# The decay gates of the gated-linear-attention layer, worked out in pairs of heads

**Trace summary.** The page is one execution under the profiler, slowest core; times in us unless marked ns, Lnnn a source line. Parts: engine busy times, 40 slices in busy tenths (PEclk is TensorE's granted clock), DMA queues, the critical chain, the costliest instruction groups (busy, mean ns, idle before and its releaser), DMA issues.

```text
span 2643.9 us, 49449 instructions
## 1 busy us (share of the span) xinstructions
PE 2579.3 (98%) x21576; PEld 2260.9 (86%) x21576; DVE 1408.4 (53%) x2134; ACT 1018.9 (39%) x1524; POOL 301.5 (11%) x303
## 2 busy tenths in 40 slices
PE   8998899999999999999999999999999999999998
PEld 6678898777778777899999999987867889999998
DVE  5757676545465664465554354366456345433434
ACT  4334255433254452444233243344343234422323
POOL 0210003100000020141200020132101002000001
PEclk9999999999999999999999999999999999999999
DMA  5213122222332343222233334322254333333332
GB/s 171 73 50 115 41 65 66 73 65 73 103 105 78 107 139 88 84 69 73 74 91 92 91 95 138 88 73 80 73 176 136 96 96 118 91 89 96 89 96 81
DMA packets 428863, 244.31 MB, mean 92 GB/s; under 512 B 11814, under 2 KB 420893, under 8 KB 428128
## 3 DMA queue, kind: packets, MB, share of 16 engines
q1 hardware_dynamic: 428648, 241.15, 31.7%
HBM read 220.85 MB, written 21.10 MB: 92 GB/s over the span
## 4 chain that ended last, share of the span: by engine, by line
PE 80%; DVE 3%; ACT 2%; issue 1%; DMA 1%; POOL 0%; SPq 0%; DVEq 0%; ACTq 0%; POOLq 0%
PE ps L610 71%; PE ps L1292 1%; PE ps L1849 1%; PE ps L2605 1%; PE ps L2621 1%; PE ps L2620 1%; PE ps L2624 1%; PE ps L1833 1%; PE ps L1822 0%; DVE w_lo L532 0%; ACT w_hi L526 0%; DMA ds_states<-state_dn 0%; ACT window_a_scores L1923 0%; PE ps L2788 0%; PE ps L2600 0%
## 5 line engine op out<-in xcount | busy, mean ns | idle before, releaser
L526 ACT ACTIVATE w_hi<-w_raw 128x1024 fp32r<-128x1024 f32 x384 | 406.3, 1059 | 1152.2 <-PE ps L610 1148.8
L610 PE MATMUL ps<-act_hi,w_hi 128*128 128x260 f32 (+1 forms) x2688 | 746.1, 332 | 10.9 <-DVE w_lo L532 8.8
L610 PE MATMUL ps<-act_hi,w_lo 128*128 128x260 f32 (+1 forms) x2688 | 720.0, 322 | 0.0
L610 PE MATMUL ps<-act_lo,w_hi 128*128 128x260 f32 (+1 forms) x2688 | 718.2, 322 | 0.0
L532 DVE TENSOR_TENSOR w_lo<-w_raw,w_hi 128x1024 fp32r<-128x1024 f32 x384 | 477.9, 1244 | 164.1 <-ACT w_hi L526 163.8
L610 PEld LDWEIGHTS ps<-act_hi,w_hi 128*128 128x128 f32 x2688 | 448.2, 190 | 67.8 <-issue 15.2
L610 PEld LDWEIGHTS ps<-act_hi,w_lo 128*128 128x128 f32 x2688 | 448.0, 190 | 41.1
L610 PEld LDWEIGHTS ps<-act_lo,w_hi 128*128 128x128 f32 x2688 | 448.5, 190 | 35.9 <-issue 1.0
L842 DVE TENSOR_TENSOR x<-x,ps 128x512 f32<-128x512 f32 (+1 forms) x160 | 110.5, 691 | 296.2 <-PE ps L610 295.8
L610 PE MATMUL ps<-op_hi_b,w_hi 128*128 128x260 f32 x1280 | 260.8, 285 | 1.1 <-DVE w_lo L532 1.1
L610 PE MATMUL ps<-op_hi_a,w_hi 128*128 128x512 f32 x640 | 261.3, 408 | 0.3 <-DVE op_lo_a L819 0.3
(11 more groups left out here) (583 smaller groups left out, 2524.3 us busy)
## 6 DMA issues: line engine op xcount, KB each, us to landing
w_raw<-mlp_w_up SPq DMA_DIRECT2D x128, 512.0 KB, 4.1
w_raw<-mlp_w_down SPq DMA_DIRECT2D x128, 512.0 KB, 3.8
w_raw<-gla_w_in SPq DMA_DIRECT2D x48, 512.0 KB, 3.8
w_raw<-even_w_in SPq DMA_DIRECT2D x44, 512.0 KB, 3.8
w_raw<-even_w_out SPq DMA_DIRECT2D x16, 512.0 KB, 4.1
w_raw<-gla_w_out SPq DMA_DIRECT2D x16, 512.0 KB, 3.9
x_store_b<-x SPq DMA_DIRECT2D x2, 2080.0 KB, 10.2
x<-x_store_b SPq DMA_DIRECT2D x2, 2080.0 KB, 9.0
```

Of the source, the lines that this page charges most:

```text
L526: c.nc.scalar.activation(c.w_hi[:, slot], c.w_raw[:, slot], ACT.Copy).then_inc(c.hi_done, 1)
L610: last = t.matmul(c.ps[:, bank + i, 0:half.width], w[:, slot, k, :], x[:, k, half.cols(i)], start=(k == 0 and n == 0), stop=(k == KT - 1 a ...
```

**Old kernel.**

- median of 3 runs: 2647.42 us (2647.22 to 2652.25)
- profiled execution, span: 2643.9 us
- TensorE matmuls busy: 2579.3 us, 98% of the span
- VectorE / ScalarE busy: 1408.4 us, 53% / 1018.9 us, 39%
- chain that ended last: 80% TensorE, 71% in line 610
- TensorE's waits for `w_lo`, whole span: 9.9 us in 4 waits, longest 4.4 us
- from one product taken to the next, undisturbed, first half (1018.11 to 1023.69 us): 5.58 us
- the same, second half (1634.10 to 1639.87 us): 5.77 us
- gates in the trace: first half 982 to 1006 us, second half 1599 to 1623 us

**Task.**

```python
glog = jax.nn.log_sigmoid((gdown @ w_gate_up + b_gate).astype(f32)) / GLA_TAU
...
G = jnp.cumsum(gi, axis=2)        # in chunks of 64 tokens
```

**Patch.** The gate tile and the tile of exponentials hold all four heads instead of two. VectorE takes the four heads' sums out of PSUM one by one, but -|y| and the last subtraction are one instruction for two heads; the four scans stay. ScalarE's exponentials and logarithms are one instruction for two heads, and their order is Exp, Exp, Ln, Ln instead of Exp, Ln four times over. The steps are laid out anew: [9, 4, 4, 6, 3, 3] dense steps instead of [9, 4, 4, 4, 4, 4], the same sum. In the second half TensorE's products for heads 2 and 3 come one step earlier.

```diff
--- before.py
+++ after.py
@@ -2366,21 +2366,21 @@
         self.c, self.half, self.need, self.logs = c, half, need, logs
         n = half.n
         self.wg = area("gate_up", [P, P])
-        self.y, self.t1, self.mask = area("gate", [P, 2, n]), area("gate_exp", [P, 2, n]), area("chunk_mask", [P, n])
+        self.y, self.t1 = area("gate", [P, HEADS, n]), area("gate_exp", [P, HEADS, n])
+        self.mask = area("chunk_mask", [P, n])
         hs = range(HEADS)
         turn = half.index
         self.T = Turn(c.marks("gg_by_tensor", " ".join(f"p{h}" for h in hs)), turn)
-        self.S = Turn(c.marks("gg_by_scalar", " ".join(f"e{h} l{h}" for h in hs)), turn)
-        self.V = Turn(c.marks("gg_by_vector", "y0 low0 y1 low1 min0 sum0 y2 low2 min1 sum1 y3 low3 min2 sum2 min3 sum3"),
-                      turn)
+        self.S = Turn(c.marks("gg_by_scalar", "exp0 exp1 log0 log1"), turn)
+        self.V = Turn(c.marks("gg_by_vector", "y0 y1 low0 y2 y3 low1 min0 sum0 sum1 min1 sum2 sum3"), turn)
         self.G = Turn(c.marks("gg_by_gpsimd", "mask0 mask1"), turn)
         self.loaded, self.copied = c.sem("gg_loaded"), c.sem("gg_rows_copied")
-        self.paces = [9] + [4] * (HEADS + 1)
+        self.paces = [9, 4, 4, 6, 3, 3]
 
     def over(self, eng):
         eng.wait_ge(*self.V.at("sum3"))
         eng.wait_ge(*self.T.at("p3"))
-        eng.wait_ge(*self.S.at("l3"))
+        eng.wait_ge(*self.S.at("log1"))
 
     def before(self, eng):
         c = self.c
@@ -2427,23 +2427,30 @@
                                               c.proj[half.name][part, G_D, half.cols(i)], start=True, stop=True)
                     if i == half.pieces - 1:
                         last.then_inc(*self.T(f"p{h}"))
-            for _ in range(at_once):
-                yield
+            yield
 
     def bank(self, h):
         return 4 + h * self.half.pieces % 4
 
+    def pair(self, ap, n):
+        return ap[:, 2 * n:2 * n + 2]
+
     def scalar(self, act):
         c, a = self.c, self.c.nc.scalar.activation
         yield
         self.before(act)
-        for h in range(HEADS):
-            e = self.t1[:, h % 2]
-            act.wait_ge(*self.V.at(f"low{h}"))
-            a(e, e, ACT.Exp).then_inc(*self.S(f"e{h}"))
-            act.wait_ge(*self.S.at(f"e{h}"))
-            a(e, e, ACT.Ln, bias=c.ones[:, 0:1]).then_inc(*self.S(f"l{h}"))
-            yield
+        yield
+        for n in range(2):
+            e = self.pair(self.t1, n)
+            act.wait_ge(*self.V.at(f"low{n}"))
+            a(e, e, ACT.Exp).then_inc(*self.S(f"exp{n}"))
+            if not n:
+                yield
+        for n in range(2):
+            e = self.pair(self.t1, n)
+            act.wait_ge(*self.S.at(f"exp{n}"))
+            a(e, e, ACT.Ln, bias=c.ones[:, 0:1]).then_inc(*self.S(f"log{n}"))
+        yield
 
     def vector(self, dve):
         c, v, half = self.c, self.c.nc.vector, self.half
@@ -2451,33 +2458,34 @@
         yield
         self.before(dve)
 
-        def start(h):
-            yy, e = self.y[:, h % 2], self.t1[:, h % 2]
-            bank = self.bank(h)
-            sums = c.ps[:, bank, 0:half.width] if half.pieces == 1 else c.ps[:, bank:bank + 2, 0:half.width]
-            dve.wait_ge(*self.T.at(f"p{h}"))
-            if h >= 2:
-                dve.wait_ge(*did.at(f"sum{h - 2}"))
-            v.tensor_scalar(half.folded(yy), sums, c.vcols[:, V_GB + h:V_GB + h + 1], None, ALU.add
-                            ).then_inc(*did(f"y{h}"))
-            dve.wait_ge(*did.at(f"y{h}"))
-            v.scalar_tensor_tensor(out=e, in0=yy, scalar=-1.0, in1=yy, op0=ALU.mult, op1=ALU.min
-                                   ).then_inc(*did(f"low{h}"))
-
-        def end(h):
-            yy, e = self.y[:, h % 2], self.t1[:, h % 2]
-            dve.wait_ge(*self.S.at(f"l{h}"))
-            v.scalar_tensor_tensor(out=yy, in0=yy, scalar=0.0, in1=e, op0=ALU.min, op1=ALU.subtract
-                                   ).then_inc(*did(f"min{h}"))
-            dve.wait_ge(*did.at(f"min{h}"))
+        def start(n):
+            for h in (2 * n, 2 * n + 1):
+                bank = self.bank(h)
+                sums = c.ps[:, bank, 0:half.width] if half.pieces == 1 else c.ps[:, bank:bank + 2, 0:half.width]
+                dve.wait_ge(*self.T.at(f"p{h}"))
+                v.tensor_scalar(half.folded(self.y[:, h]), sums, c.vcols[:, V_GB + h:V_GB + h + 1], None, ALU.add
+                                ).then_inc(*did(f"y{h}"))
+            dve.wait_ge(*did.at(f"y{2 * n + 1}"))
+            yy = self.pair(self.y, n)
+            v.scalar_tensor_tensor(out=self.pair(self.t1, n), in0=yy, scalar=-1.0, in1=yy, op0=ALU.mult, op1=ALU.min
+                                   ).then_inc(*did(f"low{n}"))
+
+        def end(n):
+            yy = self.pair(self.y, n)
+            dve.wait_ge(*self.S.at(f"log{n}"))
+            v.scalar_tensor_tensor(out=yy, in0=yy, scalar=0.0, in1=self.pair(self.t1, n), op0=ALU.min, op1=ALU.subtract
+                                   ).then_inc(*did(f"min{n}"))
+            dve.wait_ge(*did.at(f"min{n}"))
             dve.wait_ge(*self.G.at("mask1"))
-            v.tensor_tensor_scan(self.logs[:, h], self.mask[:], yy, 0.0, ALU.mult, ALU.add).then_inc(*did(f"sum{h}"))
-        start(0)
-        yield
-        for h in range(HEADS):
-            if h + 1 < HEADS:
-                start(h + 1)
-            end(h)
+            for h in (2 * n, 2 * n + 1):
+                v.tensor_tensor_scan(self.logs[:, h], self.mask[:], self.y[:, h], 0.0, ALU.mult, ALU.add
+                                     ).then_inc(*did(f"sum{h}"))
+        for n in range(2):
+            start(n)
+            yield
+        yield
+        for n in range(2):
+            end(n)
             yield
 
 
```

**Effect.** Run time went down by 0.51%.

The changed kernel takes 2634.61 us (median of 4 runs, 2633.24 to 2635.94) against 2648.74 us (4 runs of the kernel before, 2647.22 to 2652.25): ratio 0.9949, 95% interval 0.9937 to 0.9961. That is faster by 0.5%, about 14 us, and more than the 9.5 us that were forecast. The profiled execution has a span of 2631.5 us.

The account below looks back on a forecast made before the run. The prediction took TensorE to bound the kernel: 8.8 us of waits for low parts plus perhaps 0.7 us of slower restarts gave an expected gain of 9.5 us, to 2637.9 us, range 2635.8 to 2642.2.

Parts of the forecast that it names:

- That TensorE alone counts, and only by its waits for low parts at the gates: At the gates, TensorE stands still only for low parts of weight tiles: 5.1 us first half, 3.7 us second.
- That the waits vanish, by a sum of durations laid out on the new order: At both halves' gates, all three waits go, saving 8.8 us, with under 1 us to spare.
- That about 12 table loads go but are not the gain: At ScalarE's gate lines, about 12 of 14 table loads go, 15 us of ScalarE, but the gain is TensorE's waits.
- The strongest way to the other side, that VectorE's bunched 3.7 us fall behind logarithms as late as before: At the gates, each half's wait grows by 3.7 us, giving about 2654 us; chance of slower 0.03.
- Restarting after a wait, the first products also took some tenths longer, together perhaps 0.7 us: TensorE's first products behind the waits ran some tenths of a us longer; removing this saves perhaps 0.7 us together.

**Why the prediction was right in its direction and too small.**

The main cause: ScalarE came too late to the high parts of three weight tiles (two in the first half, one in the second), because exponentials and logarithms in turn, with a table load of 1.28 us at each change, stood ahead of them in its order. TensorE waited 5.1 + 3.7 us for the low parts that follow them, and behind the long wait of each half it ran at half its clock for some us. With the change no such wait is left. The two stretches around the gates, each from the last product taken before the gates to the fifth after it, take 13.6 us less (37.36 to 29.18 us and 36.76 to 31.36 us), nearly the whole gain of 14.1 us (2648.74 to 2634.61).

- *That TensorE alone counts, and only by its waits for low parts at the gates:* right about the place. The lists of its waits after the change have none there. But the waits were 8.8 of the 13.6 us; the slow products behind them were the rest.
- *That the waits vanish, by a sum of durations laid out on the new order:* right. For the first half it put the low part at 997.5 us and TensorE's need at 998.5, in the times of the kernel before. The profiled execution of the changed kernel reached the gates 1.95 us later (982.70 against 980.75), and there the low part ended at 999.45, just as the sum has it, and was needed at 1000.77, 0.3 us later than the sum has it. In the second half the forecast was 0.7 us to spare, and it was 1.5.
- *That about 12 table loads go but are not the gain:* right. With pairs in the old order Exp, Ln, Exp, Ln, four loads (5.1 us of ScalarE) came back, and both stretches stayed the same to 0.01 us. Single heads with all exponentials first also gave 29.17 and 31.35 us. Only with both undone, single heads and in turn, did 7.0 us of waits return, and the time was 2646.04 us, 1.9 us below the kernel before. So from the new step layout, which gives about that much by itself, each of the two is enough: what counts is that ScalarE gets to the high part early enough before TensorE finishes the tile, and beyond that nothing is gained.
- *The strongest way to the other side, that VectorE's bunched 3.7 us fall behind logarithms as late as before:* it didn't come. Counted from the last product before the gates, the last logarithm of the first half ended after 12.4 us (at 995.13) instead of 21.1 us (at 1001.81).
- *"Restarting after a wait, the first products also took some tenths longer, together perhaps 0.7 us":* this is the term that failed. What went beyond the waits measured 3.1 us in the first half and 1.7 in the second, 4.8 us together, because the sum had no term for the clock. The granted clock fell to 0.50 with each long wait, and behind it the products started 0.43 us apart instead of 0.23 until it was back, in the first half from 1004.07 to about 1009.7 us. Useless products in the two waits of the kernel before, with the low parts as late as ever, kept the clock at 1.00 and took 2.6 and 1.5 us off the two stretches (2642.85 against 2647.96 us in all). So about 4.0 of the 4.8 us are shown to be the clock. The other 0.8 us are what restarting costs at full clock: with single heads in turn, two waits of together 4.2 us at a clock of 1.00 made the first stretch 4.8 us longer, so some 0.3 us for each wait, and three waits went. That the forecast 0.7 us comes near these 0.8 is luck, since it was read from products that the lower clock had slowed.

The rows were in the trace: the wait's first product lasted 0.80 us and its followers 0.63 instead of 0.39, and they were read as a few tenths in all, without looking at how many of them there were. The profile page's picture of the clock in 40 slices can't show it, since a slice is 66 us long.

The Trainium skill, "TensorE: Matmul & The Clock Gate", Part 1, says that the array's clock is gated to 1.2 GHz when the engine is idle and runs at 2.4 GHz when it is busy; the granted clock of 0.50 behind the two waits, and of 1.00 where they were filled, agrees. The skill's "ScalarE: Activation LUTs", section "Table sets: the hidden batching unit", advises doing all of one table set before the next; with the exponentials first the loads fell from 14 to 2 here, but what they were worth depended on a wait elsewhere.

**What to carry to other kernels.**

On an engine that isn't the bottleneck, ask which of its instructions the bottleneck waits for, and how much work stands ahead of it in the engine's order: a shorter order pays down to the moment when that instruction comes in time, and not beyond. Price a wait of TensorE by the granted clock of the stretch behind it, not by the wait alone: here 8.8 us of waits cost 13.6 us, 4.0 of them by the clock. And when a trace shows a slow restart, count the products until their spacing is back.

**What the runs showed that was not expected.**

- A wait's length alone didn't tell whether the clock falls. With single heads in turn, TensorE stood still for 3.1 us and went on at 1.00, and in the second half of the same execution for 2.8 us and went on at 0.52. No run shows what decides it.
- Useless products in TensorE's two long waits made the kernel before faster by 5.1 us (2647.96 to 2642.85, ratio 0.9983, 0.9974 to 0.9993).
- Going from Exp to Ln cost the load's 1.28 us and nothing visible besides: in the changed kernel the exponential ends at 991.63 us, the load runs from 991.64, and the logarithm starts at 992.94. The Trainium skill, "ScalarE: Activation LUTs", section "What ACT_TABLE_LOAD costs", adds some 1.38 us of draining to a load; the trace doesn't show it here, and the measurement decides. The same page says in "Table sets: the hidden batching unit" that one table set holds both functions; in this kernel every change between the two brought a load.
